# A hybrid decoder block on eight cores: a shifted table built by products, and one exponential over two score banks

### What is the reference?

```python
h = _rms(x, norm1_g)
u, q, k, v, qi, ki, wi, gates = split(h @ w_in)
y_ssm = s5(u)     # s[t] = abar * s[t-1] + b*u[t] (complex), y = Re(C s) + D u, gelu, GLU
# attention, by blocks of 128 queries
iscore = sum_h relu(qi_h . ki) * wi_h * w_scale            # visible keys only
idx = top_k(iscore, 256)
p = softmax(q . k[idx] / 8); y_att = p @ v[idx]            # 8 heads, one k and v
merged = sigmoid(g_ssm) * (y_ssm @ w_proj_ssm) + sigmoid(g_att) * (y_att @ w_proj_attn)
x = x + merged @ w_out
h2 = _rms(x, norm2_g)
x = x + (silu(h2 @ w_gate) * (h2 @ w_up)) @ w_down         # 2816 hidden channels
```

### What was edited?

The first table: the clearing of M00 and the eight transfers on GpSimd go. TensorE makes each of eight groups of four by eight products, whose left side is a slice of ZZ, a 16-row identity with zeros around it, shifted by 16 i8 columns; they accumulate in one bank, and ScalarE copies it to M00 as bf16. The waits for the table go to the new semaphore (left out of the diff where nothing else changes).

The attention: the two products of a key tile become one step that takes both banks, and one exponential reads 1024 columns over both and writes the whole tile. The planner gets the new steps and durations, so the static order may differ anywhere.

```diff
@@ -294,9 +294,9 @@
     for n in range(8):
         add("PE", "pair", ("m1", n), 1.3 if n % 2 else 0.02, [("ch", 24 + 2 * (n // 2) + 1), ("us", 3, 3)], prio=2.3, ring="U", freer=("mf", n))
         add("ACT", "mf", ("mf", n), 0.62, [("m1", n // 2 * 2 + 1)], prio=2.2)
-    add("POOL", "z", ("z", 0), 4.0, [("us", 3, 3)], prio=1)
-    for i8 in range(8):
-        add("POOL", "m0", ("m0", i8), 0.8, [("kf", 7), ("z", 0)], prio=1)
+    for n in range(8):
+        add("PE", "pair", ("sm", n), 1.4, [("kf", 2 * (n // 2) + 1)], prio=2.3, ring="U", freer=("sf", n))
+        add("ACT", "sf", ("sf", n), 0.62, [("sm", n)], prio=2.2)
     for i in range(3):
         af = [("m1", 7), ("wt", 7), ("kk", 7), ("km", 3)] if i == 0 else []
         add("DVE", "cs", ("cc", i), [2.3, 1.3, 2.3][i], af, prio=1)
...
@@ -377,10 +377,8 @@
                 af += [("gx", 15), ("mq", 0)]
             if kt == 0 and qt >= 2:
                 af.append(("dm", qt) if qt < 14 else ("eq", NP - 1, qt % 2))
-            add("PE", "s", ("sh", qt, kt), 0.02 + MM, af, prio=2, ring="D", freer=("eh", qt, kt))
-            add("ACT", "ex", ("eh", qt, kt), 0.6, [("sh", qt, kt)], prio=2, ring="PT", freer=("pv", qt, kt))
-            add("PE", "s", ("s", qt, kt), 0.02 + MM, [], prio=2, ring="D", freer=("ex", qt, kt))
-            add("ACT", "ex", ("ex", qt, kt), 0.6, [("s", qt, kt)], prio=2)
+            add("PE", "s", ("s", qt, kt), 0.04 + 2 * MM, af, prio=2, ring="D", freer=("ex", qt, kt), take=2)
+            add("ACT", "ex", ("ex", qt, kt), 1.02, [("s", qt, kt)], prio=2, ring="PT", freer=("pv", qt, kt))
             af = [("ex", qt, kt)]
             if kt == 0 and qt > 0:
                 af.append(("ya", qt - 1))
...
@@ -874,6 +873,8 @@
                     e.wait_ge(w_ev.sem, w_ev.at(prev[1]))
                 elif prev[0] == "kk":
                     e.wait_ge(k_ev.sem, k_ev.at(prev[1]))
+                elif prev[0] == "sm":
+                    e.wait_ge(m0_ev.sem, m0_ev.at(prev[1]))
                 else:
                     e.wait_ge(m1_ev.sem, m1_ev.at(prev[1]))
 
...
@@ -978,6 +979,14 @@
                                     i = e.matmul(ps[u_bank(("m1", n - 1 + g2))][:, tsl(q)], lhsT=B_[rows, pr, 8:16, :].rearrange("p k c -> p (k c)"),
                                                  rhs=C_[rows, pr, 1:9, :].rearrange("p k c -> p (k c)"), start=(part == 0), stop=(part == 1))
                         i.then_inc(m1_mm.sem, m1_mm.up(n))
+                elif kind == "sm":
+                    n = st[1]
+                    u_free(st)
+                    e.wait_ge(k_ev.sem, k_ev.at(2 * (n // 2) + 1))
+                    for i8 in range(8):
+                        i = e.matmul(ps[u_bank(st)].rearrange("p (g t) -> p g t", g=4)[:, :, 16 * i8:128], lhsT=ZZ[0:16, 0, 112 - 16 * i8:240 - 16 * i8],
+                                     rhs=KR[:, 4 * n:4 * n + 4, 0:128 - 16 * i8], start=(i8 == 0), stop=(i8 == 7), skip_group_check=True)
+                    i.then_inc(m0_mm.sem, m0_mm.up(n))
 
         def act(e):
             e.dma_start(out=AR, in_=A_re).then_inc(lam_in.sem, 16)
...
@@ -1035,6 +1044,12 @@
                     g0 = 8 * (n // 2)
                     e.activation(out=M01[:, g0:g0 + 8, :].rearrange("p (q g2) t -> p g2 q t", g2=2)[:, n % 2], in_=ps[u_bank(("m1", n))].rearrange("p (q t) -> p q t", q=4),
                                  func=AF.Copy).then_inc(m1_ev.sem, m1_ev.up(n))
+                elif kind == "sf":
+                    n = st[1]
+                    if n == 0:
+                        e.wait_ge(us_mm.sem, us_mm.at((3, 3)))
+                    e.wait_ge(m0_mm.sem, m0_mm.at(n))
+                    e.activation(out=M00[:, 4 * n:4 * n + 4, :], in_=ps[u_bank(("sm", n))].rearrange("p (g t) -> p g t", g=4), func=AF.Copy).then_inc(m0_ev.sem, m0_ev.up(n))
                 elif kind == "qs":
                     tt = st[1]
                     e.wait_ge(q_mm.sem, q_mm.at(tt))
...
@@ -1303,15 +1318,6 @@
                 if st[0] == "cf":
                     e.wait_ge(kn.sem, kn.at(max(0, 2 * st[1] - 2)))
                     conv(e, st[1])
-                elif st[0] == "z":
-                    e.wait_ge(us_mm.sem, us_mm.at((3, 3)))
-                    e.memset(M00, 0.0).then_inc(po.sem, po.up("m00"))
-                elif st[0] == "m0":
-                    i8 = st[1]
-                    if i8 == 0:
-                        e.wait_ge(k_ev.sem, k_ev.at(7))
-                        e.wait_ge(po.sem, po.at("m00"))
-                    e.dma_start(out=M00[16 * i8:16 * i8 + 16, :, 16 * i8:128], in_=KR[:, :, 0:128 - 16 * i8]).then_inc(m0_in.sem, 16)
 
         def sp(e):
             def load_x(tt):
...
@@ -1423,14 +1429,12 @@
         def pe(e):
             def scores_free(step):
                 n = P.ring_idx[step]
-                for i in range(n, n + 2 if step[0] == "ix" else n + 1):
+                for i in range(n, n + 2):
                     prev = P.ring_seq["D"][i - 2] if i >= 2 else None
                     if prev is None:
                         continue
                     if prev[0] == "ix":
                         e.wait_ge(relu_ok.sem, relu_ok.at(prev[1:]))
-                    elif prev[0] == "sh":
-                        e.wait_ge(ex.sem, ex.at(("h",) + prev[1:]))
                     else:
                         e.wait_ge(ex.sem, ex.at(prev[1:]))
 
...
@@ -1474,6 +1478,7 @@
             e.wait_ge(front.w_ev.sem, front.w_ev.at(7))
             e.wait_ge(front.u2_ok.sem, front.u2_ok.at((3, 3)))
             e.wait_ge(front.m1_ev.sem, front.m1_ev.at(7))
+            e.wait_ge(front.m0_ev.sem, front.m0_ev.at(7))
             e.wait_ge(front.k_ev.sem, front.k_ev.at(7))
             for st in P.seq["PE"]:
                 kind = st[0]
...
@@ -1490,7 +1495,7 @@
                         rows = slice(64 * par, 64 * par + 64)
                         i = e.matmul(ps[(P.ring_idx[st] + par) % 2][:, 0:w], lhsT=QI[qt % 2][rows, hp, :], rhs=kiT2[rows, c0:c0 + w], start=True, stop=True)
                     i.then_inc(ix_mm.sem, ix_mm.up(st[1:]))
-                elif kind == "sh":
+                elif kind == "s":
                     _, qt, kt = st
                     if kt == 0:
                         if qt == 0:
...
@@ -1505,11 +1510,8 @@
                         elif qt >= 2:
                             e.wait_ge(u_in[qt % 2].sem, 32 * (qt // 2))
                     scores_free(st)
-                    e.matmul(ps[P.ring_idx[st] % 2], lhsT=UK[qt % 2][0][:, tsl(kt)], rhs=MQ[qt % 2][:, 0, :], start=True, stop=True).then_inc(s_mm.sem, s_mm.up(("h", qt, kt)))
-                elif kind == "s":
-                    _, qt, kt = st
-                    scores_free(st)
-                    e.matmul(ps[P.ring_idx[st] % 2], lhsT=UK[qt % 2][1][:, tsl(kt)], rhs=MQ[qt % 2][:, 1, :], start=True, stop=True).then_inc(s_mm.sem, s_mm.up((qt, kt)))
+                    e.matmul(ps[P.ring_idx[st] % 2], lhsT=UK[qt % 2][0][:, tsl(kt)], rhs=MQ[qt % 2][:, 0, :], start=True, stop=True)
+                    e.matmul(ps[(P.ring_idx[st] + 1) % 2], lhsT=UK[qt % 2][1][:, tsl(kt)], rhs=MQ[qt % 2][:, 1, :], start=True, stop=True).then_inc(s_mm.sem, s_mm.up((qt, kt)))
                 elif kind == "pv":
                     _, qt, kt = st
                     if kt == 0:
...
@@ -1521,7 +1523,7 @@
                         for j in range(2):
                             e.matmul(ps[2 + j], lhsT=zeros_bf, rhs=kiT2[:, 0:512], start=True, stop=False, skip_group_check=True)
                     e.wait_ge(ex.sem, ex.at(st[1:]))
-                    pt = PT[P.ring_idx[("eh", qt, kt)] % 2]
+                    pt = PT[P.ring_idx[("ex", qt, kt)] % 2]
                     for h in range(8):
                         i = e.matmul(ps[2 + h // 4][:, (h % 4) * 65:(h % 4) * 65 + 65], lhsT=pt[:, tsl(h)], rhs=vaug[:, kt, :],
                                      start=False, stop=(kt == qt), skip_group_check=True)
...
@@ -1548,7 +1550,7 @@
                 elif kind == "ym":
                     n = st[1]
                     if n == 0:
-                        e.wait_ge(front.m0_in.sem, 128)
+                        e.wait_ge(front.m0_ev.sem, front.m0_ev.at(7))
                     e.wait_ge(s_ok.sem, s_ok.at(n // 2))
                     bank_free(st)
                     g2 = n % 2
...
@@ -1692,17 +1694,14 @@
                     qt = PAIR[k][g]
                     e.wait_ge(upd.sem, upd.at(("fx", k)))
                     e.activation(out=SGN[qt], in_=isc[qt], func=AF.Sign, bias=OTH[:, k, g:g + 1].bitcast(F32), accum_out=SS[:, k, g:g + 1]).then_inc(sgn_ok.sem, sgn_ok.up((k, g)))
-                elif kind == "eh":
+                elif kind == "ex":
                     _, qt, kt = st
-                    e.wait_ge(s_mm.sem, s_mm.at(("h", qt, kt)))
+                    e.wait_ge(s_mm.sem, s_mm.at((qt, kt)))
                     prev = ring_prev("PT", st)
                     if prev is not None:
                         e.wait_ge(pv.sem, pv.at(prev[1:]))
```

(14 more changed lines are left out.)

### Where does the old version spend its time?

How to read it: one execution, slowest core, us unless ns; L and a number is a source line. 1 busy time by engine, 2 the same in 40 slices (tenths; PEclk the granted TensorE clock), 3 DMA queues, 4 the chain that set the end, 5 groups by cost and what they waited for, 6 DMA issues and landing times.

```text
span 1355.3 us, 23713 instructions; the slowest of 8 cores (1334.0 to 1355.3 us)
## 1 busy us (share of the span) xinstructions
PE 1072.9 (79%) x6344; PEld 500.5 (37%) x6344; DVE 905.3 (67%) x1423; ACT 816.6 (60%) x1372; POOL 393.4 (29%) x1148
## 2 busy tenths in 40 slices
PE   0789843168675759999876899988879989997999
PEld 0346412013222224444332444433344435443444
DVE  5889834874767788888888688878869861122211
ACT  4655542447776678869776888776799745313110
POOL 0001102543466644435562322326412100110000
PEclk9989966556777869999997999998989989997999
DMA  6968565875556565344552233453623432552431
GB/s 157 240 132 128 80 99 93 129 113 135 93 168 136 148 142 168 116 139 148 176 186 82 67 140 109 142 196 122 226 99 128 149 138 89 202 181 76 150 115 55
DMA packets 52818, 182.55 MB, mean 135 GB/s; under 512 B 6496, under 2 KB 21776, under 8 KB 42112
## 3 DMA queue, kind: packets, MB, share of 16 engines
q1 hardware_dynamic: 38992, 149.18, 32.5%
q0 software_dynamic: 9040, 29.83, 16.4%
q10 hardware_dynamic: 4656, 2.03, 0.6%
HBM read 188.49 MB, written 42.99 MB: 171 GB/s over the span
## 4 chain that ended last, share of the span: by engine, by line
PE 52%; issue 13%; DVE 12%; POOL 8%; ACT 6%; DMA 6%; SPq 1%; POOLq 1%; ACTq 1%; DVEq 0%
PE psall L1629 19%; PE psall L1643 10%; PE psall L1598 7%; PE psall L1609 3%; DMA q_scratch<-arena 2%; PE psall L1508 2%; PE psall L1512 2%; DVE arena L1921 2%; PE psall L1526 2%; POOL arena L2098 2%; POOL arena L2099 2%; ACT arena L1688 1%; POOL arena L2066 1%; POOL arena L2100 1%; PE psall L898 1%
## 5 line engine op out<-in xcount | busy, mean ns | idle before, releaser
L1688 ACT ACTIVATE arena<-arena 128x1024 uint8<-128x1024 f32 (+6 forms) x224 | 303.9, 1357 | 127.8 <-POOL arena L2100 111.1
L1921 DVE TENSOR_SCALAR_CACHE_REDUCE arena<-arena 128x640 uint8<-128x640 f32 (+6 forms) x224 | 313.8, 1408 | 86.6 <-POOL arena L2100 78.5
L1629 PE MATMUL psall<-arena 128*128 128x512 bf16 x1408 | 326.1, 385 | 7.1 <-ACT arena L1776 5.2
L1598 PE MATMUL psall<-arena 128*128 128x512 bf16 x768 | 183.1, 395 | 21.8 <-DVE arena L1982 15.7
L1629 PEld LDWEIGHTS psall<-arena 128*128 128x128 bf16 x1408 | 136.5, 99 | 170.6 <-issue 19.9
L1643 PE MATMUL psall<-arena 128*128 128x512 bf16 x704 | 162.4, 382 | 3.5 <-DVE arena L2017 3.4
L2098 POOL TENSOR_SCALAR arena<-arena 128x2 int32<-128x2 f32 x210 | 62.7, 298 | 298.6 <-DVE arena L1921 180.8
L1598 PEld LDWEIGHTS psall<-arena 128*128 128x128 bf16 x768 | 74.7, 101 | 119.7 <-issue 43.6
L2017 DVE TENSOR_TENSOR arena<-arena,psall 128x512 bf16<-128x512 f32 x88 | 60.4, 687 | 76.5 <-PE psall L1629 60.5
L1701 ACT ACTIVATE arena<-psall 128x512 bf16<-128x512 f32 x136 | 80.9, 595 | 36.1 <-PE psall L1508 32.7
L1643 PEld LDWEIGHTS psall<-arena 128*128 128x128 bf16 x704 | 67.1, 98 | 82.2 <-issue 8.7
(11 more groups left out here) (248 smaller groups left out, 1606.0 us busy)
## 6 DMA issues: line engine op xcount, KB each, us to landing
arena<-wgu_scratch SPq DMA_DIRECT2D x44, 1024.0 KB, 5.4
arena<-wm_scratch SPq DMA_DIRECT2D x32, 768.0 KB, 6.3
arena<-x SPq DMA_DIRECT2D x32, 512.0 KB, 6.3
arena<-wd_scratch SPq DMA_DIRECT2D x16, 1024.0 KB, 5.7
arena<-wo_scratch SPq DMA_DIRECT2D x8, 1024.0 KB, 5.8
y<-arena SPq DMA_DIRECT2D x32, 256.0 KB, 2.2
arena<-wd_scratch SPq DMA_DIRECT2D x8, 768.0 KB, 4.9
wgu_scratch<-w_ffn_gate POOLq DMA_DIRECT2D x5, 1024.0 KB, 12.1
```

The source lines that it names most:

```text
L1598: i = e.matmul(bank(st), lhsT=w[:, o0 + 128 * kc:o0 + 128 * kc + 128], rhs=src[:, kc, :], start=(kc == 0), stop=(kc == n - 1))
L1629: i = e.matmul(bank(st), lhsT=w[:, kc, :], rhs=XB[:, kc, :], start=(kc == 0), stop=(kc == 7))
L1688: e.activation(out=jk[:, 0:width(qt)], in_=isc[qt], func=AF.Sign, bias=bias, accum_out=CNT[:, k, 1:2]).then_inc(ca.sem, ca.up((k, j)))
L1921: e.tensor_scalar(out=jk[:, 0:width(qt)], in0=isc[qt], scalar1=thr, scalar2=float(KSEL - width(PAIR[k][1])), op0=ALU.is_ge, op1=ALU.add, a ...
```

### What were the times without the change?

| what | number |
|---|---|
| median of the runs | 1353.13 us |
| the profiled execution, its own time | 1356.85 us |
| its span (slowest core, 4) | 1355.3 us |
| span of the cores | 1334.0 to 1355.3 us |
| busy: PE, DVE, ACT, POOL | 1072.9, 905.3, 816.6, 393.4 us |
| chain that ended last | PE 52%, issue 13%, DVE 12%, POOL 8%, ACT 6%, DMA 6% |
| 140 to 170 us | PE busy 26.1 us, DVE 26.5, ACT 13.2; DMA 64% |
| 170 to 190 us | PE busy 3.8 us, DVE 6.4, ACT 5.3; DMA 72%; clock 0.68 |
| 210 to 230 us | PE busy 6.1 us, clock 0.53 |
| 350 to 500 us | PE busy 92.2 of 150 us |
| 500 to 1070 us | PE busy 507.8 of 570 us |
| 1070 to 1135, 1135 to 1205 us | PE busy 59.7 of 65, 67.7 of 70 us |
| a 1024-column relu from two banks, 350 to 900 us (46 of them) | 1019 ns |
| weight conversions (1 MB each) issued in the front after 140 us | at 148.1, 159.4, 166.9, 199.5 us |
| GpSimd's bisection update, 400 to 1000 us: waits for VectorE, for ScalarE | 145.0 us, 58.6 us |
| eight 512-column products at full clock | 1.73 us, 0.22 us each |
| key tiles at 1105 to 1130 us | one per 2.40 us where eight products of the SwiGLU stand between |

### Did it help?

Change in run time: +1.2%.

| | before | after |
|---|---|---|
| median of the runs | 1354.56 us | 1369.68 us |
| ratio, 95% interval | | 1.0124 [1.0089, 1.0158] |
| profiled execution, its own time | 1356.85 us | 1367.6 us |
| mean of the eight cores' spans in it | 1341.9 us | 1356.0 us |
| busy: PE, DVE, ACT, POOL (slowest core) | 1072.9, 905.3, 816.6, 393.4 us | 1087.8, 902.9, 812.3, 388.0 us |

The forecast was 1343 us, range 1325 to 1358, so the time ended above the range: the kernel became slower where it was forecast to become faster.

A forecast was written before the change was run, and what follows sets the result against it. It took the query store to hold every engine in the front, and a nearly full TensorE to bound the attention from 1070 us. Front -5 and attention -5 gave 1353 - 5 - 5 = 1343 us, range 1325 to 1358.

The forecast's parts named there:

- The table's small transfers gone, so the stalled query store lands 6 to 10 us sooner: Front: without the eight table transfers sharing the DMA engines, the transposed queries' 19.5 us store step shortens 6 to 10 us.
- The second stall: Front: a 12.3 us stall after the first table has landed, claimed to stay unchanged.
- The 19.5 us step: Front: the chain's step storing the transposed queries; every engine waits on it, PE busy only 3.8 us from 170 to 190.
- The products fall into the busy stretch before the stall, partly into idle time, and cost 2 to 4 us: Front: 64 products, about 8 us of PE, and eight evictions, 4.8 us of ScalarE, charged only 2 to 4 us.
- 0.17 us of ScalarE less a tile: Attention: one exponential of about 1.02 us replaces 1.187 us in each of 136 tiles, 23 us of ScalarE; net -5 us.
- Both banks freed together is mostly hidden by other products: Attention: PE cannot make the next scores during the exponential, but filler products mostly hide this; counted within the net -5 us.
- The strongest way to slower: Attention: bank lockstep and new static order make PE wait 0.2 us more in 136 tiles, +27 us, giving 1375 us.
- TensorE 92 to 98% busy from 1070 us: Attention: PE 92 to 98% busy, a tile every 2.4 us, so little of the ScalarE saving is on the path.

### Why was the prediction wrong?

The change made the kernel 1.24% slower (1369.7 us against 1354.6) where 1343 us was forecast. The main cause is where the table's products stand in TensorE's fixed order: right behind a wait for the stalled store of the transposed queries and ahead of the next token tile's query and key products, which then wait for their time too. With these products alone, and the attention as before, the kernel was already 0.94% slower (1369.1 us), 10.9 us in the mean of the eight cores' spans. With the products moved behind the next tile's, 4.0 us of the 10.9 were left (1356.8 us, ratio 1.0012, interval 0.9971 to 1.0053). The rest of the loss is the one exponential over two banks, which adds 5 to 6 us to the mean span in either order of the main part (1357.6 against 1352.3 us, and 1358.4 against 1352.2).

- **The table's small transfers gone, so the stalled query store lands 6 to 10 us sooner: about right.** ScalarE copies each tile's transposed queries into a buffer, and must first wait until an earlier store has emptied it. For these stores it waited 13.7 us in the mean of the eight cores before, and 5.3 us after; in the profiles of the six experiments, all without the small transfers, it was 4.5 to 8.3 us. The stalled copy (tile 10's) came at 170.6 us in the mean instead of 176.0. The second stall, forecast to stay at 12.3 us, took 14.0 us in two waits on the slowest core before, and after the change at most 4.2 us on any core. But with the same front and two exponentials two of the eight cores had it again (13.8 and 14.7 us): it comes and goes, and the small transfers are not its only cause.
- **How much that store is worth: the step was read from one core that is not typical.** The 19.5 us step and the 16.2 us of idle TensorE belong to the slowest core. Its main part began 17.3 us after the mean of the cores, and it ended 13.4 us after their mean; over the eight cores, late beginners ended late (the correlation of begin and span is 0.93). So most of its lateness came from the front. These are its rows, and those of a quick core of the same execution:

```profile
L1066 ACT ACTIVATE arena<-psall x16: 588/597/608, 79.0 to 223.4; 128x512 bf16<-128x512 bf16 x16
...
  DMA q_scratch<-arena: 32.6, 4
```

```profile
L1066 ACT ACTIVATE arena<-psall x16: 588/597/608, 74.8 to 195.4; 128x512 bf16<-128x512 bf16 x16
...
  DMA q_scratch<-arena: 5.7, 1
```

  The same copies waited 32.6 us for stores on one core and 5.7 us on the other, and the main part began between 197.5 and 224.3 us over the cores. Which core ends last is not fixed by the program: over 17 runs of the kernel before each of the eight did at least once, 9.8 us after the mean of the cores. A step of one slowest core is one draw from that spread, and not a fixed term of the sum.
- **The products fall into the busy stretch before the stall, partly into idle time, and cost 2 to 4 us: this step failed.** The sum took 8 us of TensorE at full clock and asked how much idle time is near. It did not ask what stands behind the products in the fixed order. They stand in front of the query and key products of the next token tile (tile 12), and they wait for an eviction that itself waits for the stalled store, so they ran right after the stall. They took 12.9 us of TensorE in the mean of the cores; on the slowest core 9.9 us of the 13.2 came right after the stall, at a granted clock of 0.66 in the mean from 170 to 190 us. Between the stalled copy and the next one 21.1 us passed instead of 13.3. With the table alone it was 20.5 us, with seven eighths of its products taken away 15.7 us (ratio of the kernel 0.9997, interval 0.996 to 1.0034), and with all of them moved behind tile 12's 13.8 us. In place of 2 to 4 us the products cost about 9 us: the mean span was 10.9 us above the kernel before with all of them, and 1.8 us with an eighth of them. The 5.4 us won at the store were lost again, and the main part began 3.4 us later than before (210.4 against 207.0).
- **0.17 us of ScalarE less a tile: right; that it is worth 5 us is likely, but not shown.** 1020 ns against 595 + 593. With the banks taken together in both, two exponentials gave a mean span of 1362.3 us, and one of 1024 columns 1357.6 us: 4.7 us, from means over six and four runs whose difference is uncertain by about 3 us.
- **Both banks freed together is mostly hidden by other products: this step failed, and turned the sign of the attention.** With two exponentials of 512 columns kept, but the first exponential waiting for both score products and the first score product for both banks, the mean span rose from 1352.3 to 1362.3 us (by 8.8 us if each is taken against the runs of the kernel before beside it). TensorE's idle time ahead of the score products rose from 39.8 to 49.4 us in it. It was 31.7 us before and 48.6 us in the full change, but about half of that rise comes with the new order of the main part, where it costs nothing. Where other products stand between two tiles it is hidden, as the sum said: TensorE waited for the exponential in only 17 of 136 tiles. But those waits came to 30.6 us in all (16.3 us in 11 before); there TensorE can make nothing for the next tile while the exponential runs. The Trainium skill, "Perfetto Trace Analysis", section "Matmuls", says that independent matmul groups should rotate through different PSUM banks so that the evacuation of one overlaps the next group's products. The runs agree: that overlap was worth 9 to 10 us here, more than the 5 us or so that the shorter exponential gives.
- **The strongest way to slower, the banks freed together and the new static order, 0.2 us in each of 136 tiles, 27 us:** the banks were the right mechanism for the attention, but cost 9 to 10 us, the order cost nothing, and neither was the larger part of the loss.
- **TensorE 92 to 98% busy from 1070 us: read a little too high.** It was 92% from 1070 to 1135 us, 97% to 1205 us and only 67% from there to 1234 us. No term hangs on it.

That the new static order of the main part costs time was my first theory after the result, and nothing of it showed: with two exponentials the two orders had mean spans of 1352.2 and 1352.3 us, although in the new one the first SwiGLU begins 15 us later in the mean (506.1 against 491.3).

What stays open: the products cost 10.9 us in the mean span of ten runs of the table alone, and 3.3 us of that show at the begin of the main part in its profile. So the products' delay in the front is followed through to the main part for a third of the loss only; that the rest hangs on them too rests on the two kernels in which they were moved or cut. Another 4.9 us show there as a longer wait between the end of the state-space products and the first merge product (8.1 us after 3.2), where the 1 MB load of the normed x is awaited. That wait was 5.6 to 7.4 us in the four other profiles with two exponentials, those with little of the loss among them, so one execution of each cannot say whose it is. Of the 4.0 us of mean span that stay when the products stand late, no run shows a cause.

### What carries over to other kernels?

Read a stall on all cores before it becomes a term: here the slowest core of the profiled execution was slow mostly because it drew the longest stall. In a fixed order, ask of added work what it stands in front of and what its buffer waits for, not only whether its engine is idle nearby; the same products cost 0.9% in front of tile 12's and 0.1% behind them (interval -0.3 to 0.5%). One instruction over two banks saved its fixed part (0.17 us) in each tile, and gave up the overlap of the two; count the tiles that stand close together first.

### What did the runs show of the hardware?

- An exponential of 512 columns from PSUM took 595 ns and one of 1024 columns from two banks 1020 ns, so, worked out from the two, 0.83 ns a column and 0.17 us fixed.
- Eight products of a 16-row table, 288 columns each in the mean, took about 2.0 us a group at 1.2 GHz (7.83 us for four groups, 0.85 ns a column). Eight products of 128 rows and 512 columns in the same stretch took 3.36 us, 0.82 ns a column: that only 16 rows were in use made the products no shorter. On another core, where TensorE had not stood idle ahead of them, the same four groups took 4.60 us (core 3, granted clock 0.93).
- In one execution of one program the eight cores waited between 5.7 and 32.6 us for the same 16 stores of 128 KB each.
